# First chunk of a GLA stage: an earlier root, earlier keys, and a gating product on GpSimd

**Profile.** The page is one execution under the profiler, slowest core; times in us unless marked ns, Lnnn a source line. Parts: engine busy times, 40 slices in busy tenths (PEclk is TensorE's granted clock), DMA queues, the critical chain, the costliest instruction groups (busy, mean ns, idle before and its releaser), DMA issues. The chain is left out here.

```text
span 2896.5 us, 31387 instructions
## 1 busy us (share of the span) xinstructions
PE 2755.3 (95%) x10366; PEld 1626.5 (56%) x10367; DVE 1058.4 (37%) x1635; ACT 572.8 (20%) x1074; POOL 813.1 (28%) x992
## 2 busy tenths in 40 slices
PE   7997999997999899999999898999999999999996
PEld 4564888864666556666666566444444444444443
DVE  3333233334657677832111273322222222222224
ACT  3213333324434200011000230111111111111112
POOL 1000222101334000000000012555655555565553
PEclk8998999998999999999999898999999999999997
DMA  6520000021010111212112120688777788888874
GB/s 239 226 96 25 16 16 23 15 67 33 23 44 23 46 28 34 72 33 80 48 26 102 46 104 0 233 283 270 242 250 208 257 300 280 282 265 264 294 241 145
DMA packets 162802, 382.19 MB, mean 132 GB/s; under 512 B 24595, under 2 KB 111711, under 8 KB 134793
## 3 DMA queue, kind: packets, MB, share of 16 engines
q1 hardware_dynamic: 130449, 311.52, 30.2%
q0 software_dynamic: 32256, 69.33, 10.4%
HBM read 339.65 MB, written 72.94 MB: 142 GB/s over the span
## 5 line engine op out<-in xcount | busy, mean ns | idle before, releaser
L2568 PE MATMUL ps<-big 128*128 x1536 | 675.5, 593 | 3.2 <-SPq L2495 1.8
L2568 PEld LDWEIGHTS ps<-big 128*128 128x128 f32 x1536 | 284.3, 190 | 325.7 <-issue 325.7
L2520 POOL DMA_INDIRECT big<-u_rows,big x384 | 393.7, 1025 | 169.9 <-issue 85.4
L1756 PE MATMUL ps<-big 128*128 128x352 f32 x1152 | 346.8, 461 | 5.7 <-SPq L1692 5.7
L2578 PE MATMUL ps<-big 128*128 x768 | 345.8, 593 | 3.4 <-ACT big L2632 3.4
L1756 PEld LDWEIGHTS ps<-big 128*128 128x128 f32 x1152 | 219.7, 191 | 129.1 <-SPq L1692 6.1
L2673 DVE SCALAR_TENSOR_TENSOR big<-big,ps 128x256 f32<-128x256 f32 x96 | 64.0, 667 | 570.9 <-ACT big L2622 570.7
L2578 PEld LDWEIGHTS ps<-big 128*128 128x128 f32 x768 | 145.4, 190 | 188.4 <-issue 188.4
L846 PE MATMUL ps<-big 128*128 128x352 f32 x576 | 206.0, 464 | 2.1 <-DMA big<-in_w_in 2.0
L1301 PE MATMUL ps<-big 128*128 128x352 f32 x576 | 187.1, 473 | 12.8 <-DVE big L1521 7.8
L2536 POOL DMA_INDIRECT y_rows<-big x96 | 155.9, 1624 | 126.6 <-issue 61.2
(11 more groups left out here) (557 smaller groups left out, 3120.7 us busy)
## 6 DMA issues: line engine op xcount, KB each, us to landing
big<-in_exp_w_gate SPq DMA_DIRECT2D x64, 1024.0 KB
big<-in_exp_w_up SPq DMA_DIRECT2D x64, 1024.0 KB
big<-in_exp_w_down SPq DMA_DIRECT2D x64, 1024.0 KB
big<-in_ada_w SPq DMA_DIRECT2D x24, 1024.0 KB, 7.5
big<-in_w_in SPq DMA_DIRECT2D x48, 512.0 KB, 4.1
big<-in_w_in SPq DMA_DIRECT2D x6, 1024.0 KB, 5.3
big<-in_w_branch SPq DMA_DIRECT2D x24, 256.0 KB, 4.5
big<-u_rows,big POOLq DMA_INDIRECT x384, 5.9
```

The source lines that it names most:

```text
L1756: ins = pe.matmul(ps[:, c, 0:CW], ring_g[:, q % 2, j, :], k.hT[:, j, c * CW:(c + 1) * CW], start=(j == 0), stop=(j == KT - 1))
L2520: g.indirect_dma_start(out=x_rows[:, u, x * 256:(x + 1) * 256], out_offset=None, in_=u_quarters, in_offset=bass.IndirectOffsetOnAxis(idx_i ...
L2568: ins = pe.matmul(ps[:, 2 + u, :].rearrange("p (g f) -> p g f", f=FF), xT[:, u, j, :], gate_up[:, j], start=(j == 0), stop=(j == KT - 1))
```

**Starting point.**

| what | value |
|---|---|
| median of 3 runs | 2899.44 us (2897.51 to 2901.99) |
| the profiled execution's own time | 2898.27 us |
| its span in the profile | 2896.5 us |
| TensorE busy | 2755.3 us (95%) |
| VectorE / ScalarE / GpSimd busy | 37% / 20% / 28% |
| TensorE busy, 700 to 721 us (21.0 us) | 15.77 us, granted clock 0.85 |
| TensorE busy, 768 to 805 us (37.0 us) | 31.02 us, granted clock 0.91 |

**Task.**

```python
o_a, dn_S = gated_delta_rule(q, k, v, beta, g, dn_S0)
o_a = gated_rmsnorm(o_a, dn_norm_w, dn_z)          # y = o * rsqrt(mean(o*o) + EPS) * w * silu(z)
log_a = jax.nn.log_sigmoid((glr @ gla_gate_w + gla_gate_b).astype(F32)) / GLA_TAU
o_b, gla_S = gla_recurrence(...)                   # exact chunked form, 4 heads, dk = 64, dv = 128
ca, cg = jnp.split(conf_in, 2, axis=-1)
... ca * jax.nn.sigmoid(cg) ...                    # GLU, input of the depthwise convolution
```

**Modification.** ScalarE takes the square root behind the z(0) units and ahead of the gates(1) units, where it stood behind the latter. VectorE forms the keys of step 0 for pair 0 behind the reciprocal and ahead of all spread drains, and those for pair 1 behind the drains of spread 0 and 1; both stood behind all twelve drains. The gating product z * src goes from VectorE, at the drain of the first glu unit, to GpSimd, behind the queries of step 2 and ahead of the differences of step 3. The first glu drain waits for it.

```diff
--- before.py
+++ after.py
@@ -1413,9 +1413,10 @@
             drain(ends[5])
             for h in range(H):
                 act.activation(sq[:, h, :], src[:, h, :], ACT.Square).then_inc(squared, 1)
-            drain(ends[order["gates", 1, NCH - 1]])
+            drain(ends[order["z", 0, NCH - 1]])
             act.wait_ge(by_dve, drains("sum"))
             act.activation(fac[0:8, :], fac[0:8, :], ACT.Sqrt).then_inc(rooted, 1)
+            drain(ends[order["gates", 1, NCH - 1]])
             decays(0, 0)
             drain(first_steps)
             act.sem_inc(O_drained, 1)
@@ -1478,6 +1479,10 @@
                     for p in range(2):
                         ins = g.memset(kexp[p], 0.0)
                     ins.then_inc(kexp_zeroed, 1)
+                if i == 2:
+                    g.wait_ge(by_act, drains("z", 3))
+                    for h in range(H):
+                        g.tensor_tensor(z[:, h, :], z[:, h, :], src[:, h, :], ALU.mult).then_inc(oa_done, 1)
 
         @block.vector
         def _(v):
@@ -1507,12 +1512,7 @@
                         v.scalar_tensor_tensor(src[:, y, cs], src[:, y, cs], weight, ps[:, bank, 0:CW], ALU.mult, ALU.mult).then_inc(by_dve, 1)
                     else:
                         if (y, c) == (0, 0):
-                            v.wait_ge(by_dve, drains("spread", H - 1))
-                            v.wait_ge(by_act, drains("z", 3))
-                            for h in range(H):
-                                ins = v.tensor_tensor(z[:, h, :], z[:, h, :], src[:, h, :], ALU.mult)
-                            ins.then_inc(oa_done, 1)
-                            v.wait_ge(oa_done, 1)
+                            v.wait_ge(oa_done, H)
                             st(v.memset(glu[:, 0:2, 0:CFK], 0.0))
                         if (y, c) == (2, 0):
                             v.wait_ge(s0_stored, 16 * H)
@@ -1572,9 +1572,10 @@
             v.memset(S[1][:, :, :], 0.0).then_inc(S_drained, 1)
             v.wait_ge(rooted, 1)
             v.reciprocal(fac[0:8, :], fac[0:8, :]).then_inc(inverted, 1)
+            keys(0, 0)
+            drain(ends[order["spread", 1, NCH - 1]])
+            keys(0, 1)
             drain(first_steps)
-            for p in range(2):
-                keys(0, p)
             for i in range(NC + 1):
                 u = i % 2
                 for p in range(2):
```

**Predicted.** TensorE, busy 95% of the span, was taken as the bound, so only its gaps could pay: 4.7 + 0.5 - 0.4 = 4.8 us saved. Predicted 2894.5 us, 8 times in 10 between 2889.5 and 2898.5.

**Effect.** Run time stayed within half a per cent, down by 0.16%.

The changed kernel took 2894.74 us (median of 22 runs) beside 2899.47 us for the kernel before on the same chips. The ratio is 0.9984, with a 95% interval of 0.9978 to 0.9991: 4.7 us less, and between 2.6 and 6.4 us less by that interval. The profiled execution took 2894.24 us with a span of 2892.5 us.

A forecast was written before the change was run, and what follows sets the result against it.

The forecast's parts named there:

- the first gap: TensorE's 5.2 us wait ahead of step 0's scores; with earlier keys they start near 716.9 instead of 721.59, saving 4.7 us.
- the clock: At step 0's 28 score products (3.36 us): a clock that stays up could add 1.5 us; a third counted, 0.5 us.
- the second gap: TensorE's 5.97 us at 792.62, waiting for a glu drain behind VectorE's gating; stays with a new cause, 0.4 us lost.
- 0.8 us of delay for the gates: Root ahead of the gates delays them and the scan some 0.8 us; reciprocal ends near 705.5 instead of 704.7.
- The forecast of 0.4 us of loss: At the second gap: GpSimd's four products hold step 3's differences, so the glu drain ends where it did or 0.4 us later.
- nothing behind the stage has a start of its own: Behind the stage: no later work starts independently, so the summed 4.8 us saving passes on whole.
- The way to slower: GpSimd's products take 20 us, twice the estimate, holding keys and TensorE 10 us longer: 2905 us; chance of slower 0.04.

**Why the prediction was right, and which of its steps missed.**

The forecast was 2894.5 us; measured were 2894.74 us against 2899.47 us, a ratio of 0.9984 (0.9978 to 0.9991). The sum came out with the time, 4.8 us forecast and 4.7 measured, but its terms did not: by the traces the first gap was counted 1.9 us too high, the clock 1.1 us too low and the second gap 0.6 us too dear, and 1.1 us more were lost behind it. That these nearly cancel is luck, and the measured 4.7 us have an interval of 2.6 to 6.4 us themselves.

**The main cause: the earlier keys.** With the keys alone moved, the kernel took 2894.37 us, ratio 0.9984 (0.9972 to 0.9996), which is as much as the whole change brings. TensorE's wait of 5.20 us ahead of step 0's scores disappears, and with it the low clock behind it: the 28 score products take 1.83 us (granted clock 1.00) instead of 3.36 (0.50). The forecast named this gap and this mechanism, and both hold.

**The size of the first gap was overestimated.** The forecast had the scores start 4.7 us earlier. Counted from the last drain of the unit `sum` on VectorE, which the change doesn't touch, they start 33.2 us later instead of 36.1: 2.8 us. What it missed is a hold on GpSimd. The first key is a product of two SBUF tiles that stands ready behind the 6.68 us reciprocal on VectorE. One GpSimd difference of 0.4 us then took 7.95 us, until that key was done; the decays of pair 1 came late, ScalarE waited 4.43 us and VectorE 1.50 us, and TensorE in turn 2.68 us for a bank, behind which eight spread products took 4.33 us. With only the first key moved behind one spread drain, all differences took 0.4 us, the longest wait there was 1.09 us, the eight products took 2.98 us and the scores started at 31.3 us. So the hold costs 1.9 us, all that was missing, by one pair of traces; the timed runs of that kernel (ratio 0.9991, 0.9978 to 1.0005) don't resolve it.

The Trainium skill, in "SBUF — State Buffer" (section "Who interferes with whom"), says that a DVE instruction with two SBUF inputs contends with a GpSimd instruction that reads SBUF, and that one with at most one SBUF input, outside the modes that use both ports, doesn't. The traces agree: beside the reciprocal alone the differences stayed at 0.40 us. The runs also show the time of the hold. With the keys alone moved it ran from about 699.0 us, when the key became free to go (698.94) while the reciprocal was running, although the key itself began at 704.78. In the changed kernel the key had been free since 697.92, two differences still ran freely from 698.90 on, and the hold began at 699.62, just behind the start of the reciprocal (699.55). In both it began once the key was free and next in line behind a running reciprocal.

**The clock was counted at a third.** The forecast took 0.5 us of a possible 1.5 for scores at full clock, as "the spreads leave TensorE half idle". All of it came: the product behind the scores starts 35.2 us from the drain (721.70) instead of 39.6 (725.16), so TensorE is 4.4 us ahead there, against 5.2 us forecast for the two terms together. The reason given was wrong: in the kernel before, the 24 spread products run without a gap for 9.24 us at a granted clock of 1.00. The low clock of the scores came with the 5.20 us of waiting behind them.

**The root was taken for a cost only.** The forecast counted 0.8 us of delay for the gates. The reciprocal did end 0.6 us later (19.8 us from the drain instead of 19.2). But with the root alone moved the scores start 1.9 us earlier, as ScalarE is back sooner at the z drains: TensorE's wait there falls from 3.80 to 1.36 us, and the 16 products behind it take 5.00 us instead of 6.69. The timed ratio of that kernel is 0.9999 (0.9989 to 1.0009), which doesn't resolve so little. On top of the keys the trace shows nothing of it: the scores start at 33.2 us in the changed kernel and at 32.8 us with the keys alone (in an execution whose 16 products took 7.66 us). In the latter a difference was held for 6.86 us too, but nobody waited for it; only where the root has brought ScalarE forward does it come upon the held GpSimd. Without the hold, the scores started at 31.3 us.

**The gating product: forecast as nothing, and nothing.** The forecast put four products of 2.46 us on GpSimd (9.9 us; measured 9.58), saw the differences of step 3 behind them, and expected the gap at the glu drain to stay. It went from 5.97 to 5.77 us. With the gating alone moved the ratio is 1.0004 (0.9992 to 1.0016), and with the product placed behind those differences the gap fell to 4.01 us, which shows that they were the new cause. The forecast of 0.4 us of loss was off by its sign and 0.6 us.

**The gain was taken to pass on whole.** The forecast had no term between the second gap and the end ("nothing behind the stage has a start of its own"). When TensorE resumes behind the glu gap, the changed kernel is 4.6 us ahead; at the next stage's first product 3.6 us; at the end of the span 4.95 us. The 1.1 us in the stage were lost to the clock: in the first 7.7 us behind the gap the granted clock is 0.66 (0.74 before), and in step 3's part 32 products of 8 columns take 4.91 us instead of 3.74, though TensorE then doesn't wait 1.59 us any more. With the keys alone nothing was lost there, and the next stage began 5.2 us earlier. With all three moves and the first key one drain later nothing was lost either (170.5 us from the gap's end to the next stage, 170.9 before and 171.9 in the changed kernel), so the loss doesn't come with the moves as such; single traces can't say more.

**The way to slower didn't come.** The forecast's price for it, 10 us, needed GpSimd's four products to take 20 us, 5 us each; they took 2.4 us each.

**What to carry to other kernels.**

When the last wait ahead of a stage ends with work that doesn't need what it queues behind, as the keys did behind twelve drains, move that work into the waits of the drains; the gain is the gap and the clock that falls with it. Work that is moved to an idle engine is free only if nothing on the path stands behind it in that engine's order: ask what comes next there, and not only how busy the engine is. And don't queue a VectorE product of two SBUF tiles right behind a long instruction while GpSimd has short work on the path.

**What the runs showed of the hardware that was not expected.**

- A VectorE product of two SBUF tiles that stood ready behind a reciprocal of 6.68 us held one GpSimd difference, an instruction of 0.4 us, for 6.86 us (with the keys alone moved) and 7.95 us (the changed kernel), from 5.8 and 6.5 us before it began itself. Beside the same reciprocal with no such product behind it, GpSimd's differences took 0.40 us each.
- It works the other way too: beside GpSimd's products of 128 x 1056, two VectorE products took 1.22 and 2.29 us instead of 0.42 and 0.19. Masks (inputs in PSUM and SBUF) and reductions kept their times beside the same work: 2.36 and 3.80 us, with 2.36 and 3.73 us before. The kernel before has such a meeting on its path: its first queries took 2.98 us beside the second key, instead of 2.09 in step 2, and 0.9 us of the wait of 5.20 us are that.
- Behind the same wait of 3.80 us the same 16 products took 6.69 us in one execution and 7.69 and 7.66 us in two others. From 4 to 6 us behind the restart the granted clock was 1.00 in the first and 0.65 and 0.63 in the others. A difference of 1 us between two single traces is within that.
